# The last gated-linear-attention layer: one 256-token sum for the context state, and the gates of both directions at once

## The edit

In the last layer the heads' loop is replaced by one of its own. The 256 tokens of context enter the state in one sum per direction: two 128-row products accumulate in a bank, and VectorE copies the bank to the state once. For this the gates have a second running sum over all 256 context tokens beside the one per chunk of the latents. The three steps of state and four of output over the latents stay. The gates of both directions are issued one after the other, each in a bank and in buffers of its own; the bias is put in by ScalarE (Relu and Abs of the negated sum) where VectorE added it before. The projection of the next head's output gate is dealt out in eight pieces over four steps. `keep_on` is gone from this layer. Both outputs of a head go through one bank.

```diff
@@ -512,6 +512,20 @@
     if (h, d) == (0, 1):
         return [b.silu[:, KC - 1 - n, :] for n in range(5)]
     return [a[:] for a in b.part] + [b.rstd[:]]
+
+
+def closing_buffers(b, d):
+
+    if d:
+        lat = lambda n: b.silu[:, n, S:T2]
+        two = lambda n: b.silu[:, n:n + 2, S:T2]
+        return two(0), two(2), two(4), lat(6), lat(7)
+    two = lambda a: a[:].rearrange("p (a t) -> p a t", a=2)
+    return two(b.part[0]), two(b.part[1]), two(b.rstd), b.part[2][:, 0:S], b.part[3][:, 0:S]
+
+
+def closing_gate_bank(b, d):
+    return b.bank[7 if d else 4]
 
 
 def join_bank(k):
...
@@ -1090,12 +1104,84 @@
+        def closing_gates(h, d):
+            mm(closing_gate_bank(b, d)[:, :], b.wg2[32 * d:32 * d + 16, h * P:(h + 1) * P],
+               b.g1[32 * d:32 * d + 16, :], start=True, stop=True).then_inc(*R.made("zg_ready"))
+
+        def closing_weights(h):
+            if h >= 2:
+                pe.wait_ge(*R.next("ot_taken", 2))
+            for d in range(2):
+                z, kd, cum, eb, kb = closing_buffers(b, d)
+                pe.wait_ge(*R.next("kd_ready"))
+                for tt in range(4):
+                    last = nc.tensor.transpose((turn_bank, closing_gate_bank(b, 1))[d][:, tt * P:(tt + 1) * P],
+                                               kd[:, tt // 2, tt % 2 * P:(tt % 2 + 1) * P], ident)
+                last.then_inc(*R.made("kdt_ready"))
+            for d in range(2):
+                kb, qb = closing_buffers(b, d)[4], gated_queries(b, h, d)
+                for n in range(S // GCH):
+                    half, o = 64 * (n % 2), 2 * GCH * d + n // 2 * GCH
+                    last = mm(gate_bank[half:half + 64, o:o + GCH],
+                              kb[:, n * GCH:(n + 1) * GCH], qb[:, n * GCH:(n + 1) * GCH], start=True, stop=True)
+            last.then_inc(*R.made("att_ready"))
+
+        def closing_scan():
+            for h in range(GH):
+                ahead = h + 1 < GH
+                beside = slow_unit(b.xn, t) if ahead else iter(())
+                out = bank[6]
+                values = lambda rows, a: b.gv[rows, a, h * DV:(h + 1) * DV]
+                for d in range(2):
+                    pe.wait_ge(R.sems["kdt_taken"], R.value("m kdt_ready") + (d - 1))
+                    for a in (2, 3):
+                        last = mm(bank[d][:, 0:DV], turned_keys(b, h, d)[:, a, :], values(slice(0, P), a),
+                                  start=(a == 2), stop=(a == 3))
+                    last.then_inc(*R.made("s_ready"))
+                pe.wait_ge(*R.answered("att_ready", "att_taken"))
+                if ahead:
+                    for d in range(2):
+                        closing_gates(h + 1, d)
+                    next(beside)
+                    next(beside)
+                for j in range(4):
+                    n = (j, 3 - j)
+                    rows = [slice(64 * (n[d] % 2), 64 * (n[d] % 2) + 64) for d in range(2)]
+                    place = [out[rows[d], n[d] // 2 * DV:(n[d] // 2 + 1) * DV] for d in range(2)]
+                    if j > 1:
+                        for d in range(2):
+                            mm(place[d], b.att[h % 2][0][rows[d], n[d] // 2, :], values(rows[d], n[d] // 2),
+                               start=False, stop=False)
+                    pe.wait_ge(*R.next("s_taken", 2))
+                    if h and j == 0:
+                        pe.wait_ge(*R.next("o_taken"))
+                    if j < 3:
+                        for d in range(2):
+                            mm(bank[d][:, 0:DV], turned_keys(b, h, d)[rows[d], n[d] // 2, :],
+                               values(rows[d], n[d] // 2), start=True, stop=True).then_inc(*R.made("s_ready"))
+                    for d in range(2):
+                        last = mm(place[d], gated_queries(b, h, d)[:, n[d] * GCH:(n[d] + 1) * GCH],
+                                  b.gs2[d][j % 2], start=(j == 0), stop=(j == 3))
+                    if j == 3:
+                        last.then_inc(*R.made("o_ready"))
+                    if h and j == 1:
+                        for c in range(2):
+                            turn(h - 1, c, range(2), turn_bank[:, c * S:(c + 1) * S])
+                    for _ in range(2 if j < 2 else 1):
+                        next(beside, None)
+                if ahead:
+                    assert next(beside, None) is None
+                    closing_weights(h + 1)
+
         def first_gates(k):
             if k < 2:
-                gate_input(0, k)
+                (closing_gates if last_layer else gate_input)(0, k)
 
         def first_weights(k):
-            if 1 <= k < 3:
+            if last_layer:
+                if k == 1:
+                    closing_weights(0)
+            elif 1 <= k < 3:
                 weights(0, k - 1)
 
         behind_norm(i, 0, T2, (T2, asked(i)), single=True)
@@ -1109,11 +1195,11 @@
         pe.wait_ge(R.sems["chunk_taken"], 2 * at[("gla_r", i // 3)])
 
         CHUNK = ((4, 5, 6, 7, 0, 1, 2, 3), (7, 6, 5, 4, 3, 2, 1, 0))
-        for h in range(GH):
+        if last_layer:
+            closing_scan()
+        for h in () if last_layer else range(GH):
             ahead = h + 1 < GH
             beside = slow_unit(b.xn, t) if ahead else iter(())
-            if last_layer and h:
-                keep_on(2, bank[0])
             pe.wait_ge(*R.answered("kdt_ready", "kdt_taken"))
             for s in range(8):
                 n = [CHUNK[d][s] for d in range(2)]
...
+        def closing_log_gate(h, d):
+            z, ab, cum, eb, enb = closing_buffers(b, d)
+            act.wait_ge(*R.next("zg_ready"))
+            o = d * GH + h
+            x = closing_gate_bank(b, d)[:].rearrange("p (a t) -> p a t", a=2)
+            fn(z, x, ACT.Relu, bias=b.small[:, 48 + o:49 + o], scale=-1.0).then_inc(*R.made("act_step"))
+            fn(ab, x, ACT.Abs, bias=b.small[:, 48 + o:49 + o], scale=-1.0).then_inc(*R.made("act_step"))
+            act.wait_ge(*R.own("act_step"))
+            fn(ab, ab, ACT.Exp, scale=-1.0).then_inc(*R.made("act_step"))
+            act.wait_ge(*R.own("act_step"))
+            fn(ab, ab, ACT.Ln, bias=1.0).then_inc(*R.made("zlog_ready"))
+
+        def closing_decays(h, d):
+            z, ab, cum, eb, enb = closing_buffers(b, d)
+            act.wait_ge(*R.next("cum_ready"))
+            fn(eb, cum[:, 0, :], ACT.Exp, scale=1.0 / 16).then_inc(*R.made("expb_ready"))
+            fn(enb, cum[:, 0, :], ACT.Exp, scale=-1.0 / 16).then_inc(*R.made("expb_ready"))
+            act.wait_ge(*R.next("gaps_ready"))
+            fn(z, z, ACT.Exp, scale=1.0 / 16).then_inc(*R.made("kd_exp"))
+
         def turned(h, d):
             act.wait_ge(*R.next("kdt_ready"))
-            nc.scalar.copy(turned_keys(b, h, d), bank[5][:].rearrange("p (a t) -> p a t", t=P)) \
+            out = closing_gate_bank(b, 1) if last_layer and d else bank[5]
+            nc.scalar.copy(turned_keys(b, h, d), out[:].rearrange("p (a t) -> p a t", t=P)) \
                 .then_inc(*R.made("kdt_taken"))
...
+        def closing_scan():
+            tables()
+            for h in range(GH):
+                ahead = h + 1 < GH
+                if h:
+                    output_norm(h - 1, 0)
+                if ahead:
+                    for d in range(2):
+                        closing_log_gate(h + 1, d)
+                    for d in range(2):
+                        closing_decays(h + 1, d)
+                        split_half(d)
+                    for c in range(2):
+                        output_gate(h + 1, c)
+                    g["taken"] += 1
+                    tables()
+                    for d in range(2):
+                        turned(h + 1, d)
+                else:
+                    split_half(0)
+                    split_half(1)
+                    gated_parts(0, 6, 1)
...
+        def closing_sum_gates(h, d):
+            z, ab, cum, eb, enb = closing_buffers(b, d)
+            dve.wait_ge(*R.next("zlog_ready"))
+            step(stt(z, z, -1.0, ab, ALU.mult, ALU.subtract))
+            way = lambda a: a if d == 0 else a[:, ::-1]
+            for a, keep in enumerate((cst("restart")[:, 0:S], cst("ones")[:, 0:1].to_broadcast([P, S]))):
+                last = nc.vector.tensor_tensor_scan(way(cum[:, a, :]), keep, way(z[:, a, :]), 0.0, ALU.mult, ALU.add)
+            last.then_inc(*R.made("cum_ready"))
+            dve.wait_ge(*R.own("cum_ready"))
+            c3 = cum[:, 0, :].rearrange("p (n t) -> p n t", t=GCH)
+            ttn(z[:, 0, :].rearrange("p (n t) -> p n t", t=GCH),
+                c3[:, :, END[d]:END[d] + 1].to_broadcast([P, 4, GCH]), c3, ALU.subtract).then_inc(*R.made("dve_step"))
+            end = (S - 1) * (1 - d)
+            sct(z[:, 1, :], cum[:, 1, :], -1.0, cum[:, 1, end:end + 1], ALU.mult, ALU.add).then_inc(*R.made("gaps_ready"))
+
+        def closing_decay(h, d):
+            z, kd, cum, eb, kb = closing_buffers(b, d)
+            q, k = b.gqk[:, h, 0:S], b.gqk[:, GH + h, :]
```

(122 more changed lines are left out.)

## The computation

```python
def step(s, inp):                      # one chunk of 64 tokens
    qc, kc, vc, gc = inp
    b = jnp.cumsum(gc, axis=-2)
    b_last = b[..., -1:, :]
    qb = qc * jnp.exp(b)
    kb = kc * jnp.exp(-b)
    a = jnp.where(mask, jnp.einsum('bhid,bhjd->bhij', qb, kb), 0.0)
    o = jnp.einsum('bhid,bhde->bhie', qb, s) + jnp.einsum('bhij,bhje->bhie', a, vc)
    kd = kc * jnp.exp(b_last - b)
    s_new = jnp.exp(b_last[..., 0, :])[..., None] * s + jnp.einsum('bhjd,bhje->bhde', kd, vc)
    return s_new, o
...
gates.append(split_heads(jax.nn.log_sigmoid(zg.astype(f32)) / GLA_TAU, GLA_HEADS))
...
oc_f, s_f = gla_chunk_scan(qc, kc, vc, gcf, s0)
oc_b, s_b = gla_chunk_scan(flip(qc), flip(kc), flip(vc), flip(gcb), s0)
ol_f, _ = gla_chunk_scan(ql, kl, vl, glf, s_f)
ol_b, _ = gla_chunk_scan(flip(ql), flip(kl), flip(vl), flip(glb), s_b)
```

## Baseline

| what | us |
|---|---|
| time, median of 3 runs | 2943.9 |
| lowest and highest | 2943.01, 2944.2 |
| the profiled execution: time | 2941.52 |
| the profiled execution: span | 2939.7 |
| TensorE busy, share of the span | 2853.6 (97%) |
| VectorE busy | 1849.6 (63%) |
| ScalarE busy | 1144.4 (39%) |

### Its profile

One profiled execution on the slowest core, in us unless ns is written; L12 is line 12 of the kernel. 1 busy time (PEld: TensorE's weight loads), 2 busy tenths in 40 slices (PEclk: granted clock), 3 DMA queues, 4 the chain that ended last, 5 costly groups with the idle time before them and its releaser, 6 DMA issues.

```text
span 2939.7 us, 43355 instructions
## 1 busy us (share of the span) xinstructions
PE 2853.6 (97%) x18374; PEld 2330.3 (79%) x18374; DVE 1849.6 (63%) x2681; ACT 1144.4 (39%) x1646; POOL 322.5 (11%) x290
## 2 busy tenths in 40 slices
PE   9999999999999999999999999999999999998999
PEld 8888888997955788786667887876778878774899
DVE  4477776557465577755876777557567775556554
ACT  3345565444254422233344222345442223434443
POOL 1000003011002201111011110200111102000110
PEclk9999999999999999999999999999999999997999
DMA  8837324554211344432213444330144433221353
GB/s 295 332 136 258 130 101 158 187 187 174 101 44 44 143 159 184 172 117 99 73 44 150 173 178 146 128 113 29 44 154 171 177 145 128 101 72 44 131 185 129
DMA packets 59617, 406.74 MB, mean 138 GB/s; under 512 B 6520, under 2 KB 9848, under 8 KB 11168
## 3 DMA queue, kind: packets, MB, share of 16 engines
q1 hardware_dynamic: 58224, 399.74, 37.2%
q0 software_dynamic: 1200, 4.23, 0.5%
HBM read 402.34 MB, written 1.09 MB: 137 GB/s over the span
## 4 chain that ended last, share of the span: by engine, by line
PE 86%; DVE 8%; ACT 4%; issue 2%; POOL 1%; DVEq 0%; ACTq 0%; POOLq 0%
PE bank L626 25%; PE bank L628 24%; PE bank L627 24%; DVE xnlo L2572 1%; DVE wlo L2106 1%; DVE part L2581 1%; PE bank L1140 1%; PE bank L732 1%; PE bank L1190 1%; ACT whi L1396 1%; PE bank L1302 1%; PE bank L1284 1%; PE bank L1268 1%; PE bank L1144 1%; PE bank L1068 1%
## 5 line engine op out<-in xcount | busy, mean ns | idle before, releaser
L2106 DVE TENSOR_TENSOR wlo<-raw,whi 128x2048 fp32r<-128x2048 f32 (+2 forms) x260 | 591.4, 2275 | 409.5 <-ACT whi L1396 409.3
L1396 ACT CAST whi<-raw 128x2048 fp32r<-128x2048 f32 (+2 forms) x260 | 487.7, 1876 | 633.8 <-PE bank L628 628.3
L626 PE MATMUL bank<-xnhi,whi 128*128 128x512 f32 (+2 forms) x1760 | 659.3, 375 | 19.1 <-DVE xnlo L2572 9.5
L628 PE MATMUL bank<-xnhi,wlo 128*128 128x512 f32 (+2 forms) x1760 | 646.1, 367 | 0.0
L627 PE MATMUL bank<-xnlo,whi 128*128 128x512 f32 (+2 forms) x1760 | 644.9, 366 | 0.0
L626 PEld LDWEIGHTS bank<-xnhi,whi 128*128 128x128 f32 (+1 forms) x1760 | 332.4, 189 | 118.7 <-issue 51.1
L628 PEld LDWEIGHTS bank<-xnhi,wlo 128*128 128x128 f32 (+1 forms) x1760 | 332.7, 189 | 57.3 <-issue 0.5
L627 PEld LDWEIGHTS bank<-xnlo,whi 128*128 128x128 f32 (+1 forms) x1760 | 333.1, 189 | 53.8 <-issue 0.9
L626 PE MATMUL bank<-hidhi,whi 128*128 128x512 f32 (+1 forms) x1024 | 373.1, 364 | 0.0
L627 PE MATMUL bank<-hidlo,whi 128*128 128x512 f32 (+1 forms) x1024 | 371.9, 363 | 0.0
L628 PE MATMUL bank<-hidhi,wlo 128*128 128x512 f32 (+1 forms) x1024 | 371.7, 363 | 0.0
(11 more groups left out here) (355 smaller groups left out, 4139.4 us busy)
## 6 DMA issues: line engine op xcount, KB each, us to landing
raw<-in_wall SPq DMA_DIRECT2D x317, 1024.0 KB, 4.8
vraw<-in_wall SPq DMA_DIRECT2D x60, 1024.0 KB, 4.8
x<-in_x SPq DMA_DIRECT2D x2, 1024.0 KB, 6.6
bias<-relative_offsets POOLq DMA_DIRECT2D x2, 768.0 KB, 6.7
x<-relative_offsets POOLq DMA_DIRECT2D x2, 768.0 KB, 9.4
out<-x SPq DMA_DIRECT2D x1, 1024.0 KB, 4.8
aqk<-aqk POOLq DMA_DIRECT2D x2, 256.0 KB, 3.3
cst<-in_cst SPq DMA_DIRECT2D x1, 492.0 KB, 10.9
```

What stands on the lines that cost most here:

```text
L626: mm(out, wh, xh, start=first, stop=False)
L628: return mm(out, wl, xh, start=False, stop=last)
L1396: nc.scalar.copy(b.whi[u % SPL][:, rows, cols], b.raw[pos % RAW][:, rows, cols]).then_inc(*R.made("hi_ready"))
L2106: ttn(b.wlo[u % SPL][:, rows, cols], b.raw[blocks[u] % RAW][:, rows, cols], b.whi[u % SPL][:, rows, cols], ALU.subtract).then_inc(*R.made( ...
```

## A guess before measuring

TensorE was taken to set the scan's length, partly idle and at a lowered clock. Three heads gaining 13 us in all and the last about 3 us made 16 us: 2943.9 to 2928 us, 8 times in 10 between 2917 and 2939.

## Measured

Faster: a run takes 1.3% less time than it did.

| kernel | time, us (median; lowest to highest) | ratio to before, 95% interval |
|---|---|---|
| before | 2944.05 (2943.01 to 2944.58) | 1 |
| after | 2905.03 (2903.97 to 2906.57) | 0.9868 (0.9856 to 0.988) |

The change makes the kernel faster by 39.0 us, 1.3%. The profiled execution took 2903.97 us, its span 2902.1 us, its mean granted clock 0.996 (0.989 before).

A forecast was written before the change was run, and what follows sets the result against it.

The forecast's parts named there:

- the work named: Per head on TensorE's chain: four state steps, some 2.5 us at full clock, replaced by about 1.7 us of full-height products.
- 20.5 to 18: TensorE's work per head at full clock, in us: about 20.5 before the change, about 18 after it.
- The added running sum and ScalarE function: A second running sum and a ScalarE function per direction, said to run beside TensorE; no time was given.
- The upper end: Gain of a head in the scan if idle time and lost clock go: about 8 us.
- the middle: Gain taken between 2.6 and about 8 us a head: 4.3 us, for three heads 13 us.
- The 2.9 us of idle time: TensorE's idling at the end of a head's first stretch, about 2.9 us, put behind the gates of the backward direction.
- Four steps of latency: In the last head, which has nothing to prepare, four steps fall straight out, about 3 us.
- The way to a slower end: Joint gate wait longer than the two before, clock at half throughout: 36 us a head, 2957 us; chance of slower 0.06.
- The unused products: Products on TensorE whose result is not used, removed by the change: 1.72 us per head.

## Afterwards

### Why the prediction was right in direction and wrong in size

The forecast was 2928 us, 16 us faster, with a range from 2917 to 2939. Measured were 2905.03 us, 39.0 us faster, ratio 0.9868 (0.9856 to 0.988).

**Main cause.** The change shortened the way of the next head's gates and of the state so far that TensorE stands still for them by 1 us at most in one piece, where it was 3.1 us, and with that it mostly kept its clock: 3.5 us of the scan at half the clock instead of 48. In the scan of the four heads idle time fell from 13.7 to 5.7 us and the mean clock rose from 0.77 to 0.97. That is 20 to 22 us of lost clock recovered out of 39.5 us, 8.0 us of idle time, and 9 to 11 us of work taken out; the spread is idle time at the lower clock, which can count as either. That the clock is a cause was shown by a kernel changed so that the gates of the two directions come one after the other again: unused products in TensorE's waits, 18 us of added work, brought the clock of its scan from 0.81 to 1.00 and its time down by 7.7 us.

**What held.** TensorE set the length, and the context sum removed about the work named: four steps of 0.63 us became 1.73 us of full-height products. A head's work at full speed went from 20.3 to 17.0 us by the windows; 20.5 to 18 was said. The added running sum and ScalarE function run beside TensorE.

**The step that failed.** "If idle time and lost clock stay as they are, a head gains 2.6 us; if they go, about 8. I take 4.3 in the middle." Two things are wrong in it. The upper end does not follow from the prediction's own numbers: a head of 30.6 us with 18 us of work left gains 12.6 us if all idle time and lost clock go, not 8. And there was no reason for the middle: most of them went. A head that prepares another gained 11.0 us on the mean: 5.6 lost clock, 2.1 idle, 3.3 work. Three of them gave 33 us where 13 were said.

**The wait that was misread.** The 2.9 us of idle time were put down to the gates of the backward direction. They stood ahead of the fourth context step: TensorE waited for the state's update of the third (2.92 us), which on VectorE came behind the running sum of the next head's forward gates. In the kernel after, one update still stands behind such a sum, but TensorE's waits for the states come to 1.3 us in the whole scan, all in its last head.

**The last head.** Four steps of latency were said to fall out, 3 us. It gained 6.5 us, and hardly any of it is work: its clock rose from 0.68 to 1.00 (4.3 to 5.1 us) and its idle time fell by 1.8 us. The lost clock there was left out of the sum.

**Why the gains do not add.** With both parts undone, the context in four steps and the gates one after the other, the kernel stood 8.3 us below before. The context sum alone brought 6.1 us more, which is hardly clear of noise, the gates at once alone 11.9, both 30.7; 12.7 us, good to about 8, come only with both. With the context sum alone, work falls out but the wait for the serial gates stays (17.2 us idle, clock 0.81). With the gates at once alone, the context steps wait for their own states (12.7 us idle, clock 0.88). Only with both did the waits become short (5.7 us idle, 1 us at most in one piece) and the clock stay up (0.97). Own buffers and banks for the gates, the bias on ScalarE and the unused products left out share what remains, the 8.3 us; how, wasn't separated.

**The way to a slower end.** It was said that one joint wait for the gates could hold the clock at half throughout, 2957 us. The joint wait is at most 1 us in one piece, and the clock of the scan was 0.97. A kernel in which one wait of 2.6 to 3.5 us was put back into every head took 2919.4 us, 14.4 us more, with 10.5 us more idle time and 4.4 us more lost clock; its scan's clock was 0.92, so one such wait in a head does not by itself bring the 0.77 of before either.

**The unused products.** They were counted as 1.72 us a head of plain work. The kernel before without them had a scan 5.5 us shorter in the one execution traced, and a time 2.2 us lower, which can't be told from no change; by its interval it is 4.1 us at most. The clock did not fall. What these products cost stays open.

### What to carry to other kernels

Where TensorE sets the length but its clock is below 1 in a stretch, split that stretch into work, idle time and lost clock before pricing a change, and ask what each change leaves to wait for: removing work alone can come back as idle time at a lower clock. Add up both ends of such a bracket from the same split before choosing a point in it. When two serial ways meet in a loop (here the state and the next gates), shortening both can be worth more than the sum of each. The order of the instructions on another engine may be the wait: here a state update of 0.48 us stood behind a running sum for another head.

### What the runs showed of the hardware

A wait of about the same length cost very different amounts of clock. Before, 2.92 us idle were followed by 13.7 us at 0.50 in one head and 10.3 us in the next, with TensorE busy 13.1 and 9.7 us of them. In the kernel with one wait put back into every head, 3.52 us idle were followed by 3.5 us at half in one head and 6.9 us in the next, and the 2.55 us of its first head by no fall at all (1.00 throughout that head). Nor does it take a long wait: in the kernel after, waits of 0.96 and 0.62 us were followed by 3.5 us at half in one head, and the same two waits in the next head by no fall; in the last head of before, 10.3 us at half came after waits of at most 0.96 us. What starts and what ends the low stretch was not separated. In the kernel before and in the one with the waits put back it held much the same kinds of work: half-height products, reads of the state, pieces of the projection.

Work that is thrown away can pay: 21 products of 0.86 us in its waits made a kernel 7.7 us faster. In the kernel before, the six that stood there did not hold the clock up (0.77 with, 0.81 without); they stood at the end of a head, at the full clock, and the long wait came after them.
